# A gated feed-forward network by Strassen-like products: eighteen tiles in pairs with a separate output stage, and four plain tiles

**Trace summary.** One profiled execution on the slowest core, in us unless ns is written; L12 is line 12 of the kernel. 1 busy time (PEld: TensorE's weight loads), 2 busy tenths in 40 slices (PEclk: granted clock), 3 DMA queues, 4 the chain that ended last, 5 costly groups with the idle time before them and its releaser, 6 DMA issues.

```text
span 3434.5 us, 46272 instructions
## 1 busy us (share of the span) xinstructions
PE 3366.4 (98%) x18366; PEld 2715.4 (79%) x18366; DVE 1686.5 (49%) x2296; ACT 1363.0 (40%) x2114; POOL 1388.7 (40%) x875
## 2 busy tenths in 40 slices
PE   7999999999999999999999999999999999999998
PEld 5888887777777878788888878888886887888786
DVE  6333324545534877655554354023355246555587
ACT  5333234344323555433332356233323353344444
POOL 2311123444422564866664654311121565444102
PEclk9999999999999999999999999999999999999999
DMA  4221213231234523111112334212343432344743
GB/s 118 78 62 46 67 59 93 73 107 50 74 125 153 198 86 106 55 55 56 56 53 68 95 104 129 74 60 84 99 139 100 127 92 74 125 151 167 232 125 96
DMA packets 387237, 335.97 MB, mean 98 GB/s; under 512 B 16304, under 2 KB 328496, under 8 KB 385232
## 3 DMA queue, kind: packets, MB, share of 16 engines
q1 hardware_dynamic: 356560, 286.88, 27.2%
q10 hardware_dynamic: 30464, 46.14, 4.0%
HBM read 260.72 MB, written 72.25 MB: 97 GB/s over the span
## 4 chain that ended last, share of the span: by engine, by line
PE 82%; DVE 6%; ACT 3%; POOL 3%; issue 3%; DMA 1%; SPq 0%; POOLq 0%; DVEq 0%; ACTq 0%
PE psum L1974 26%; PE psum L281 14%; PE psum L2604 14%; PE psum L2634 6%; PE psum L1592 5%; PE psum L4529 5%; PE psum L1108 2%; PE psum L587 2%; POOL w_lo L1925 2%; PE psum L1639 1%; PE psum L1189 1%; ACT w_hi L1906 1%; POOL m_lo L2088 0%; PE psum L1629 0%; PE psum L1101 0%
## 5 line engine op out<-in xcount | busy, mean ns | idle before, releaser
L1925 POOL TENSOR_TENSOR w_lo<-w_raw,w_hi 128x1024 fp32r<-128x1024 f32 (+1 forms) x239 | 573.0, 2397 | 1160.6 <-ACT w_hi L1906 1138.9
L1906 ACT ACTIVATE w_hi<-w_raw 128x1024 fp32r<-128x1024 f32 (+1 forms) x243 | 251.3, 1034 | 464.0 <-PE psum L1974 423.7
L281 PE MATMUL psum<-x_hi,w_hi 128*128 128x512 f32 x832 | 360.6, 433 | 7.4 <-ACT gate L325 3.9
L1974 PE MATMUL psum<-x_hi,w_hi 128*128 128x512 f32 x912 | 341.4, 394 | 2.5 <-DVE w_lo L1934 1.0
L1974 PE MATMUL psum<-x_hi,w_lo 128*128 128x512 f32 x912 | 336.9, 389 | 0.0
L1974 PE MATMUL psum<-x_lo,w_hi 128*128 128x512 f32 x912 | 336.8, 389 | 0.0
L281 PE MATMUL psum<-x_hi,w_lo 128*128 128x512 f32 x832 | 327.9, 394 | 0.0
L281 PE MATMUL psum<-x_lo,w_hi 128*128 128x512 f32 x832 | 326.6, 393 | 0.0
L1974 PEld LDWEIGHTS psum<-x_hi,w_hi 128*128 128x128 f32 x912 | 170.8, 188 | 42.6 <-issue 6.3
L281 PEld LDWEIGHTS psum<-x_hi,w_hi 128*128 128x128 f32 x832 | 157.1, 189 | 58.4 <-issue 19.4
L1974 PEld LDWEIGHTS psum<-x_lo,w_hi 128*128 128x128 f32 x912 | 171.2, 188 | 37.0 <-issue 1.9
(11 more groups left out here) (781 smaller groups left out, 7901.0 us busy)
## 6 DMA issues: line engine op xcount, KB each, us to landing
w_raw<-in_w_in SPq DMA_DIRECT2D x105, 512.0 KB, 4.5
merge_raw<-gates ACTq DMA_DIRECT2D x48, 512.0 KB, 4.4
x_raw<-mlp_forms SPq DMA_DIRECT2D x91, 256.0 KB, 3.0
gates<-gate SPq DMA_DIRECT2D x32, 512.0 KB, 3.0
w_raw<-in_w_ffn_up SPq DMA_DIRECT2D x60, 256.0 KB, 3.0
mlp_forms<-mlp_staged SPq DMA_DIRECT2D x13, 1024.0 KB, 3.9
w_raw<-in_w_ffn_up SPq DMA_DIRECT2D x24, 512.0 KB, 3.9
mlp_forms<-x_raw SPq DMA_DIRECT2D x13, 768.0 KB, 6.3
```

What stands on the lines that cost most here:

```text
L281: last = pe.matmul(bank, w[:, k, :], x[:, k, half(h)], start=(k == 0 and j == 0), stop=(k == KT - 1 and j == 2))
L1906: act.activation(self.view(self.c.wh, i), self.view(self.c.wr, i), ACT.Copy).then_inc(self.sig["w_hi"], 1)
L1925: pool.tensor_tensor(self.view(self.c.wl, i), self.view(self.c.wr, i), self.view(self.c.wh, i).bitcast(F32), ALU.subtract).then_inc(self.s ...
L1974: last = pe.matmul(self.bank(t, h)[0:m, :], w[:, k, col:col + m], x(k)[:, 512 * h:512 * h + 512], start=(k == 0 and n == 0), stop=(k == nk ...
```

**Old kernel.**

| what | before |
|---|---|
| time, median of three runs (lowest to highest) | 3436.06 us (3432.41 to 3436.12) |
| profiled execution: its own time, span of the profile | 3436.31 us, 3434.5 us |
| busy TensorE matmul / weight load | 3366.4 us (98%) / 2715.4 us (79%) |
| busy VectorE / ScalarE / POOL | 1686.5 us (49%) / 1363.0 us (40%) / 1388.7 us (40%) |
| chain that ended last: TensorE, VectorE, ScalarE, POOL | 82%, 6%, 3%, 3% |
| mean granted TensorE clock | 0.995 |
| DMA, mean over the span | 98 GB/s |

**Reference program.**

```python
# x: [T=1024, D=1024], w_ffn_up: [1024, 2 * 2816], w_ffn_down: [2816, 1024]
u, v = split(x @ w_ffn_up)              # each [1024, 2816]
u = causal_conv_of_3_taps(u)            # per channel, along the tokens
ffn = (gelu(u) * v) @ w_ffn_down
...
x = layer_norm(ALPHA * x + ffn + ple)
```

**Patch.**

- `Gated` takes 18 tiles in place of 16, and no longer multiplies their output between the tiles. The gated values of two tiles in turn (a pair of tiles, nine in all) are kept raw; VectorE forms their four sums, and all seven operands of the pair are stored to memory.
- The up products use all eight PSUM banks in a ring. From tile 2 on, the four sums of weight blocks are made by VectorE in place of POOL. The splits of the gated values leave ScalarE and POOL.
- Behind the last tile stands an output stage of class `Down`, used before only in the second network: seven products, each over nine pairs; a step is one pair of one product, four output tiles with three matmuls each. Its operands and weights are loaded step by step.
- In `Down` each of the seven products now loads a weight block again (`LOADED`; four of seven did before), and the sums are formed one per step from product 3 on. This changes the second network's output stage too.
- `Ffn` keeps four tiles in place of six; the normalisation's affine parts 1 and 2 stand behind the first two down tiles in place of the fifth and the sixth up tile.

```diff
 class Gated(Sevens):
-    PAIRS = 16
+    PAIRS = 18
+    READ = (None, "u2", "u3", "u4", "edge1", "edge1", "h0")
+    RING = (7, 4, 6, 5, 3, 0, 2, 1)
     def raw(self, p, h):
-        return self.lo_part((p // 2) % 2, p % 2, h)[1]
+        return self.down.staged[(p // 2) % 2][:, 2 * (p % 2) + h, :]
...
     def pool_in(self, pool, p):
         for u in self.blocks(p):
             self.feed.lo(pool, u + Feed.PLACES)
-        for h in range(2):
-            pool.wait_ge(self.sig["h_hi"], 2 * p + h + 1)
-            pool.tensor_tensor(self.half_lo(p, h), self.raw(p, h), self.hh(p)[:, half(h)].bitcast(F32), ALU.subtract
-                               ).then_inc(self.sig["h_lo"], 1)
...
     def vector_in(self, dve, p):
...
         add(3, u2, u2)
+        if after and p + 1 in self.feed.elsewhere:
+            self.feed.sums_after(dve, after[0][0])
+        if odd:
+            down.stored(dve, j)
+            self.summed(dve, "h1", p - 1)
+            less(b12, b11, t1, 0)
         add(4, s1, banks[4])
...
         add(6, u3, banks[6])
+        if after and p + 1 in self.feed.elsewhere:
+            self.feed.sums_after(dve, after[4][0])
         gate(0, "c21", banks[6])
         gate(1, "c22", self.raw(p, 1))
+        if odd:
+            self.summed(dve, "h1", p)
+            less(b22, b12, t3, 1)
+            less(b22, t1, t2, 2)
+            less(b21, t2, b12, 3)
+        if p == self.PAIRS - 1:
+            for s in range(6):
+                down.lo(dve, s)
...
             for p in range(gated.PAIRS):
                 gated.tensor_in(pe, p)
-                if p >= 2:
-                    gated.tensor_out(pe, p - 2)
-            for p in range(gated.PAIRS - 2, gated.PAIRS):
-                gated.tensor_out(pe, p)
+            for m in range(4):
+                gated.in_free(pe, LAST + 1, m)
+            for s in STEPS:
+                if down.product(s) == (1, 0):
+                    for n in range(3, 7):
+                        gated.bank_read(pe, LAST, n)
+                down.tensor(pe, s)
             for c in range(2):
                 if c:
                     gated.all_added(pe)
                     pe.wait_ge(sig["quarter_lo"], sig.at("quarter_lo", 20))
-                for j in range(6):
+                for j in range(ffn.COUNT):
                     ffn.tensor_up(pe, ffn.up(c, j), gated.left if c == 0 and j < 2 else None)
...
-                    if c and j >= 3:
-                        ln2.affine(act, 0, parts[j - 3])
+                    if c and j == 3:
+                        ln2.affine(act, 0, parts[0])
                 for m in range(KT):
                     st.hi(act, ffn.downs[KT * c + m][2])
+                    if c and m < 2:
+                        ln2.affine(act, 0, parts[m + 1])
...
+            for s in STEPS:
+                i, j = down.product(s)
+                down.sums(dve, s + down.PLACES)
+                down.splits(dve, s + feed.PLACES, True)
+                down.lo(dve, s + down.PLACES)
+                if i and j < 4:
+                    down.add(dve, i - 1, j)
+            for m in range(4):
+                down.add(dve, 6, m)
...
 class Down:
-    SUMMED = (3, 4, 6)
+    LOADED = ((0, 0), (0, 1), (1, 1), (1, 0), (1, 1), (0, 0), (0, 1))
...
+        row, slot = self.rows[j], feed.slots[self.loads[s] % feed.SLOTS]
+        if i > 3:
+            dve.wait_ge(sig["w_sum"], sig.at("w_sum", N * (min(i, 5) - 4) + j + 1))
+        if i < 5:
+            dve.wait_ge(sig["f_pool"], feed.blocks[self.blocks[N * (0 if i == 3 else 3) + j]][5])
+        feed.arrived(dve, self.loads[s])
+        out, x, y, op = {3: (row, row, slot, ALU.subtract), 4: (row, slot, row, ALU.subtract),
+                         5: (slot, slot, row, ALU.add), 6: (slot, slot, row, ALU.subtract)}[i]
+        dve.tensor_tensor(out, x, y, op).then_inc(sig["w_sum"], 1)
...
+    def splits(self, eng, s, own):
+        if s < len(self.blocks) and (s >= Feed.PLACES and self.product(s)[0] in self.own) == own:
+            self.feed.lo(eng, self.blocks[s])
```

More of the change, by code:

```diff
@@ L2758, in plan_in @@
             self.pairs[p][n] = u, e
[L2760 to L2777, removed]
     def in_free(self, pe, p, n):
@@ L2785, in in_free, with bank_read @@
                 self.st.freed_held(pe, bank // 2)
[L2786 to L2792, removed]
-        else:
-            super().in_free(pe, p, n)
+            return
+        before = self.product_number(p, n) - 8
+        if before >= 0:
+            self.bank_read(pe, 1 + before // 7, before % 7)
+        elif before == -8:
+            self.st.freed_held(pe, 3)
+        else:
+            self.bank_read(pe, 0, before + 7)
+    def bank_read(self, pe, p, n):
+        if n:
+            self.summed(pe, self.READ[n], p)
+        else:
+            self.first_kept(pe, p)
     def left(self, pe, t):
         b = 2 * self.st.places[t][0]
[L2799 to L2803, removed]
+        for bank in (b, b + 1):
+            self.down.posted(pe, 5 if bank in self.down.banks[1] else 6, 3)
     def all_added(self, pe):
-        pe.wait_ge(self.sig["added"], self.sig.at("added", self.tiles))
+        self.down.posted(pe, 6, 3)
     def blocks(self, p):
@@ L2874, in gate, with less @@
             dve.tensor_tensor(self.raw(p, h), v, self.conv(h), ALU.mult).then_inc(sig["summed"], 1)
+        down, j, odd = self.down, p // 2, p % 2
+        b11, b12, b21, b22 = (down.staged[j % 2][:, i, :] for i in range(4))
+        t1, t2, t3 = down.apart
+        after = self.pairs.get(p + 1)
+        def less(x, y, out, n):
+            dve.wait_ge(sig["forms"], sig.at("forms", 4 * j + n))
+            dve.tensor_tensor(out, x, y, ALU.subtract).then_inc(sig["forms"], 1)
         self.first_kept(dve, p)
+        self.summed(dve, "h1", p - 1)
         add(1, s1, u2)
@@ L2880, in vector_in @@
         self.summed(dve, "u3", p)
+        if not odd:
+            down.stored(dve, j - 1)
         add(3, u3, self.raw(p, 1))
         add(3, u2, u2)
+        if after and p + 1 in self.feed.elsewhere:
+            self.feed.sums_after(dve, after[0][0])
+        if odd:
+            down.stored(dve, j)
+            self.summed(dve, "h1", p - 1)
+            less(b12, b11, t1, 0)
         add(4, s1, banks[4])
@@ L2892, in vector_in @@
         add(6, u3, banks[6])
+        if after and p + 1 in self.feed.elsewhere:
+            self.feed.sums_after(dve, after[4][0])
         gate(0, "c21", banks[6])
         gate(1, "c22", self.raw(p, 1))
-    def vector_out(self, dve, q):
-        for u, tiles in self.outs[q]:
-            self.vector_add(dve, tiles)
+        if odd:
[6 more added lines that the diff above has]
+                down.lo(dve, s)
     def counts(self):
-        return dict(s1=self.PAIRS, summed=len(self.SUMS) * self.PAIRS, added=self.tiles)
+        return dict(s1=self.PAIRS + 4, summed=len(self.SUMS) * self.PAIRS, added=self.down.posts(6, 3))
 class Ffn:
@@ L2953, in tensor_down @@
         self.st.product(pe, t, i, lambda k: self.hh[:, k, :], lambda k: self.hl[:, k, :], halves=halves,
-                        before=lambda k: pe.wait_ge(self.sig["h_lo"], self.SPLIT + g0 + k + 1))
+                        before=lambda k: pe.wait_ge(self.sig["h_lo"], self.H_SPLIT + g0 + k + 1))
     def scalar_up(self, act, g):
@@ L3403, in middle_group @@
     first_add = at_("ffn_sum1", [P, T // 2], F32, offset=OFF_TAIL)[:, :]
+    staged = [at_(f"ffn_staged{b}", [P, 4, T // 2], F32, offset=o) for b, o in enumerate((OFF_S + 56 * KB, OFF_T + 8 * KB))]
+    w_rows = [at_(f"ffn_w_rows{i}", [P, 4, T // 2], F32, offset=o) for i, o in enumerate((OFF_T, OFF_T + 8 * KB))]
+    h_places = [[at_(f"ffn_form{i}_{n}", [P, T // 2], F32R, offset=OFF_S + (32 + 4 * i + 2 * l) * KB)[:, :]
+                 for l, n in enumerate(("hi", "lo"))] for i in range(6)]
     quarter_out = nc.dram_tensor("x_quarter", (P, KT // 2, T // 2), F32, kind="Internal").ap()
@@ L3467, in middle_group @@
         halves = Halves(st, sig, ln.s("affine"), x, core.a, x_raw, ple.gate_tiles[-1][0])
+        LAST, COUNT = gated.PAIRS - 1, gated.PAIRS // 2
+        h_raws = [x_raw[:, k, half(1)] for k in (4, 5, 6, 7, 0, 1)]
+        w_homes = [b[:, i, :] for b in w_rows for i in range(4)] + [x_raw[:, 2, half(1)]]
+        down = Down(core, sig, feed, "ffn", 0, COUNT, a["w_ffn_down"], [b[:, :, :] for b in staged],
+                    [x_raw[:, 4 + i, half(0)] for i in range(3)], w_homes, h_raws, h_places, (0, 0, gated.PAIRS),
+                    ((4, 6, 5, 3), (0, 2, 1, 7)), 0, (3, 4))
+        down.apart_all = x_raw[:, 4:7, half(0)]
+        down.kept = staged[0][:, :, :]
+        gated.down = down
+        feed.elsewhere.update(range(2, gated.PAIRS))
         for p in range(gated.PAIRS):
             gated.plan_in(p)
-            if p >= 2:
-                gated.plan_out(p - 2)
-        for p in range(gated.PAIRS - 2, gated.PAIRS):
-            gated.plan_out(p)
+        down.plan()
+        STEPS = range(len(down.blocks))
         st.feed = feed
```

(88 more changed lines are left out.)

56 lines of the change are left out of this document (13 added, 43 removed).

**Forecast.** The prediction took TensorE to bound the kernel where the change acts, so gain was counted in matmuls: 3436 - 29.9 saved + 15.5 given back = 3421.7 us. It expected 3421 us, range 3409 to 3434.

**Effect.** Run time stayed within half a per cent, up by 0.41%.

| | before | after |
|---|---|---|
| median of five runs (lowest to highest) | 3432.89 us (3430.48 to 3436.12) | 3446.70 us (3445.65 to 3451.52) |
| ratio of the times | | 1.0041, interval 1.0029 to 1.0053 |
| profiled execution: its own time, span | 3436.31 us, 3434.5 us | 3446.70 us, 3444.6 us |
| busy TensorE / VectorE / ScalarE / POOL | 3366.4 / 1686.5 / 1363.0 / 1388.7 us | 3342.5 / 1808.1 / 1388.8 / 1289.7 us |
| mean granted TensorE clock | 0.995 | 0.990 |

The kernel became 0.41% slower, 13.8 us by the medians. The profiled execution of before is one of its slower ones, so the two spans stand only 10.1 us apart. TensorE is busy 24 us less than before, and the kernel takes longer: the time went into stops. In the two profiles TensorE's idle time (span less busy time) grew by 34.0 us, from 68.1 to 102.1.

The account below looks back on a forecast made before the run.

Parts of the forecast that it names:

- the sum of what is given back: Costs at the output stage's borders and inside it, in the plain stage and the second network: 15.5 us in all.
- matmuls saved: Paired, output and plain stages: 2976 matmuls before, 2844 after; the 132 saved are worth 29.9 us.
- stop at the output stage's start: Entry of the output stage: seven VectorE operations of 0.68 us with their waits before the first output matmul, 5.5 us.
- waits inside the output stage: Per step of 2.7 us, VectorE has two or three operations and additions in bursts: 2 us.
- stop at its end: Exit of the output stage: the first plain strip's place is freed one step before the end, 1 us.
- plain stage, waits: Down tiles shrink to 2.7 us, POOL needs 1.39 + 1.30 us, normalisation's affine and squares sit among them: 6 us.
- second network's output stage: The second network's output stage has more loads and a denser VectorE: 1 us.
- The paired stage without the output between its tiles: A pair has 84 matmuls, 19.0 us; POOL's splits and VectorE's operations fit, so it should keep TensorE's pace.
- The rival feared most: Both output stages: VectorE falls a quarter behind TensorE's step, 46 us, giving about 3452 us; chance of slower 0.07.
- the 2.4 us that the prediction took from the second network: Second network's output stage, built alike, lost 2.4 us to one wait; cited for the 2 us inside the output stage.

**Why the prediction was wrong.**

It foretold 3421 us (3409 to 3434); the change takes 3446.7 us, 13.8 us more than before. **The main cause: TensorE's work fell by 132 matmuls, 29.9 us, as computed, but its stops grew by 34 us: 25.2 us at the two borders of the new output stage (14.7 and 10.5) and 9.2 us in the shortened plain stage; and behind five of them it ran 3.5 to 5.6 us at half the clock.** The step that failed is the sum of what is given back, 15.5 us: its places were named, its sizes were not read from the order in which each queue does its work, and the clock was put at nothing.

| term | predicted | measured |
|---|---|---|
| matmuls saved | 29.9 us | 29.9 us: the pace is 0.227 us after as before |
| stop at the output stage's start | 5.5 us | 14.7 us |
| waits inside the output stage | 2 us | none |
| stop at its end | 1 us | 10.5 us |
| plain stage, waits | 6 us | 9.2 us more (11.9 against 2.7) |
| half clock behind the stops | not counted | about 9 us, where before lost 1.6 us |
| second network's output stage | 1 us | 1.4 us with its paired stage (521.6 against 520.2 us) |

Before, TensorE also waited 1.5 us for ScalarE in its paired stage, which the change took away (its waits from 1381 to 2110 us):

```profile
PE psum L2604 <- ACT gate L2820: 1.5, 2, 1.0
```

So the rows give about 41.7 us of cost (14.7 + 10.5 + 9.2 + 7.4 + 1.4 - 1.5) against 29.9 us saved, a loss of about 12 us. In the two traces the stretch from the first paired matmul to the end of the plain stage grew by 11.1 us (697.2 against 686.1 us), with the second network's 1.4 us 12.5 us; by the medians it was 13.8 us.

*Start of the output stage.* The prediction counted VectorE's seven operations behind the last product (an addition, two gates, three subtractions, the first low part: 5.5 us) and took them to start at once. The seven themselves took 5.7 us, as priced. What was missing stood before them. With both load orders mended, TensorE's last product ended at 1721.9 us, and VectorE did this (start, length):

```profile
1723.36 2.04 DVE L2828 SCALAR_TENSOR_TENSOR gate<-psum,mid_taps,gate 128x511 f32<-128x511 f32 x4 [1.71 <-ACT gate L2805]
1725.32 0.69 DVE L2825 TENSOR_TENSOR psum<-psum,gate 128x512 f32<-128x512 f32 x1
...
1730.37 3.69 DVE L4545 TENSOR_TENSOR ffn_form_lo<-ffn_x_raw,ffn_form_hi 128x512 fp32r<-128x512 f32 x6
```

For 3.4 us it waited for ScalarE and worked on the last tile's convolution; only then came the addition. In the changed kernel ScalarE itself came 5.4 us later: it works in order and had the split of the first operand, still on its way, ahead of that convolution: 6.65 us idle. The operand was late because its load was queued behind two weight loads that wait for POOL. With those loads changed round, and nothing else, the stop fell from 14.7 to 9.3 us and the time by 6.1 us, to 3440.58 us. With four low parts made before the last gates as well, and TensorE waiting for four banks only, the stop was 5.5 us; the kernel took 3426.7 us, 2.1 us less than with both load orders alone when each is held against the kernel before timed beside it. The Trainium skill, "TensorE: Matmul & The Clock Gate", in the table of specifications at its head, calls the queues of ScalarE and VectorE strict first-in first-out; the trace agrees, a convolution whose input VectorE had finished at 1717.8 us stood behind the operand split until 1723.4 us.

*End of the output stage.* The prediction looked only at when the place for the split strip comes free, one step before the end, and gave 1 us. It did not look at the load: in program order it stood behind a wait for the last output step, so loading (6.4 us) and splitting (3.5 us) lay bare. With that load issued ahead of the wait, and nothing else changed, the stop was 2.6 us and the time 9.6 us lower, 3437.08 us.

*Plain stage.* It named the right place, the short down tiles with the normalisation among them, and a mechanism, POOL's split and sum in a 2.7 us tile, that shows in no wait inside the tiles. What the waits show: the first down tile, with four steps in place of six, no longer covers the last hidden part (4.7 us against 1.6); the up strip that follows the short down tiles is split late (2.0 us); the normalisation's sum of squares comes 3.5 us late, because the squares it adds come from ScalarE, which does the affine moved in among them in the same order. The strip is late by its load, issued when POOL had split an earlier strip; POOL itself stood idle for 1.64 us before the late split. The queue of loads, ScalarE and POOL, then VectorE's last sum of squares:

```profile
1983.20 11.90 SPq L1869 DMA_DIRECT2D w_raw<-in_w_ffn_up  x4
```
```profile
1987.65 1.06 ACT L1906 ACTIVATE w_hi<-w_raw 128x1024 fp32r<-128x1024 f32 x1 [3.12 <-DMA w_raw<-in_w_ffn_up]
```
```profile
1988.79 2.36 POOL L1925 TENSOR_TENSOR w_lo<-w_raw,w_hi 128x1024 fp32r<-128x1024 f32 x1 [1.64 <-ACT w_hi L1906]
```
```profile
2053.67 0.69 DVE L2222 TENSOR_TENSOR norm_sq<-psum,norm_sq 128x512 f32<-128x512 f32 x1 [0.67 <-ACT norm_sq L2212]
```

With sixteen tiles in pairs and six plain tiles, affine as before, all this vanished: the stage's overhead (its length less its matmuls at 0.2265 us) went from 23.9 back to 8.5 us, and the kernel was 3.8 us faster than the change although it had 8.2 us more matmuls. What of this is the tile count and what the affine's place was not tried apart.

*The clock.* Not in the sum at all. Behind five stops of the changed kernel, of 2.0 to 14.7 us, matmuls start 0.427 us apart in place of 0.227. The stretches right behind them (stretch, length, busy time of PE, PEld, DVE, ACT and POOL with instructions, then the granted clock, DMA share, GB/s):

```profile
1735.70:1739.40 3.70, 3.64 (x9) 2.93 (x10) 2.93 (x5) 0.00 (x0) 0.00 (x0) 0.55 0.97 382
...
1919.40:1923.40 4.00, 3.99 (x10) 3.14 (x11) 0.00 (x0) 0.00 (x0) 3.07 (x2) 0.51 0.55 159
...
1991.20:1995.00 3.80, 3.71 (x10) 2.93 (x11) 0.00 (x0) 0.00 (x0) 3.80 (x3) 0.55 0.47 138
2043.00:2046.50 3.50, 3.47 (x9) 2.60 (x10) 1.68 (x3) 3.44 (x6) 1.39 (x2) 0.54 0.25 72
2054.40:2060.00 5.60, 5.58 (x11) 3.76 (x12) 1.15 (x2) 3.58 (x4) 3.75 (x3) 0.51 0.41 142
```

The first four hold 38 matmuls in 15.0 us, which take 8.6 us at 0.2265: 6.4 us lost. The last also holds matmuls of the normalisation, and brings the loss to about 9 us, at most 9.5. Before, eight matmuls from 2034.9 us on ran at the lower clock, behind two waits of 0.9 us, and lost 1.6 us. The Trainium skill, "TensorE: Matmul & The Clock Gate", Part 1, tells of two states, 1.2 and 2.4 GHz, with the lower one after idleness; the granted clock of 0.51 to 0.55 right behind these five stops agrees. Not every stop brings it: behind two others, of 2.15 us (1969.2 us) and 1.75 us (2073.8 us), the granted clock was 1.00.

*What it had right.* The paired stage without the output between its tiles stays bound by TensorE, with VectorE's extra sums. The rival feared most, VectorE falling behind in the output stages, did not come: none of TensorE's waits lies between 1745 and 1908 us. (Its price did not follow from its own words: 0.3 us a step is a ninth of the 2.7 us step, not a quarter. And the 2.4 us that the prediction took from the second network as a wait of this kind was a wait for POOL's split, not for VectorE.) And the saving is real: with the two load orders and the low parts mended, the same 2844 matmuls took 3426.7 us against 3430.97 us for the kernel before (ratio 0.9984, 0.9974 to 0.9993). One sum stayed open: with sixteen tiles in pairs and both load orders mended the kernel took 3431.3 us, where matmuls saved less the waits seen gave about 3427.

**What to carry to other kernels.**

Where a stage that filled the gaps of another is moved behind it, count at the new border what each in-order queue still has ahead of the first thing the new stage needs: loads behind waits, a split ahead of a gate, low parts behind subtractions. Busy shares did not show it here: VectorE was busy 52% of the changed kernel, ScalarE 40%, POOL 37%. Fewer plain tiles saved matmuls and left shorter steps, which cover less of the loads and splits behind them, so a saving in matmuls is to be weighed against the waits of the stage that is cut. A stop can cost more than its length: behind five of the seven stops of 1.7 us or more the clock was at half.

**What the runs showed of the hardware.**

VectorE's low part, two inputs from SBUF, took 0.69 us when POOL was idle and 1.36 us when it started during a POOL split. In the changed kernel's output stage, VectorE and then POOL:

```profile
1743.28 0.69 DVE L4546 TENSOR_TENSOR ffn_form_lo<-ffn_x_raw,ffn_form_hi 128x512 fp32r<-128x512 f32 x1 [4.65 <-ACT ffn_form_hi L4535]
...
1746.93 1.37 DVE L4546 TENSOR_TENSOR ffn_form_lo<-ffn_x_raw,ffn_form_hi 128x512 fp32r<-128x512 f32 x1 [1.25 <-ACT ffn_form_hi L4535]
1749.65 1.36 DVE L4546 TENSOR_TENSOR ffn_form_lo<-ffn_x_raw,ffn_form_hi 128x512 fp32r<-128x512 f32 x1 [1.35 <-ACT ffn_form_hi L4535]
```
```profile
1746.45 1.30 POOL L2499 TENSOR_TENSOR w_lo<-ffn_w_rows,w_hi 128x512 fp32r<-128x512 f32 x1 [1.32 <-ACT w_hi L2472]
1749.17 1.29 POOL L2499 TENSOR_TENSOR w_lo<-ffn_x_raw,w_hi 128x512 fp32r<-128x512 f32 x1 [1.42 <-ACT w_hi L2472]
```

Each of the long ones shown ends 0.55 us after POOL's split has ended, as if most of its work had stood until then; the pattern was seen, not tested. Over the stage's 63 low parts the mean was 1.04 us. No wait of TensorE inside the stage shows a cost of it.
